# Gated delta rule of a two-block model: products of 128x128 replaced by products of single 64x64 chunk blocks, with a new order of the mixer's steps

## The edit

Squares keep only the two diagonal blocks: a tile of 128 rows by 64 columns per head, rows 0 to 63 one chunk and rows 64 to 127 the other. Each product of 128x128 becomes two of 64x64, one for each chunk, on alternating rows; drains, masks and decay tiles are half as wide. The transposes of L1 become products with an identity. W fills two banks, and a new copy reads both. `DENSE_ORDER` and the four `MIX` strings are new, with the same number of steps of each chain.

```diff
-DENSE_ORDER = [8, 9, 10, 11, 0, 1, 12, 13, ...
+DENSE_ORDER = [0, 1, 8, 9, 10, 11, 12, 13, ...
 MIX = {
...
     "POOL": (
-        "MNUNUKDDDDDKDDDDDKDDDXDDKDDDDDFFXFF"
+        "MNNUUKDDDDDKDDDDDKDDXDDDKDDDDDFFXFF"
...
-                "Y": [5], "Z": [4, 5], "ZT": [4], "W": [5], "U": [4],
+                "Y": [5], "Z": [4, 5], "ZT": [4], "W": [4, 5], "U": [4],
...
-        d_QK = r.take(u=3, h=4, n=P)
+        d_QK = r.take(u=3, h=4, n=CHUNK)
...
-        d_decay = after_conv.take(h=4, n=P)
-        d_M = after_conv.take(h=4, n=P)
-        d_inv = after_conv.take(h=4, n=P)
-        d_invT = after_conv.take(h=4, n=P)
-        d_Y = after_conv.take(h=4, n=P)
+        d_decay = after_conv.take(h=4, n=CHUNK)
+        d_M = after_conv.take(h=4, n=CHUNK)
+        d_inv = after_conv.take(h=4, n=CHUNK)
+        d_invT = after_conv.take(h=4, n=CHUNK)
+        d_Y = after_conv.take(h=4, n=CHUNK)
...
+            chunks = [slice(CHUNK * c, CHUNK * c + CHUNK) for c in range(2)]
...
                 for n, h in enumerate(heads(g)):
-                    mm = pe.matmul(at(acc, n), ident[0:8, h:h + 1].to_broadcast([8, P]),
-                                   gc_rows[0:8, t, :], start=True, stop=True)
+                    for rows in chunks:
+                        mm = pe.matmul(at(acc, n, HD)[rows], ident[0:8, h:h + 1].to_broadcast([8, CHUNK]),
+                                       gc_rows[0:8, t, rows], start=True, stop=True)
...
+            def d_blocks(acc, left, right):
+
+                for n in range(4):
+                    for chunk in chunks:
+                        mm = pe.matmul(at(acc, n, HD)[chunk], left(n)[chunk], right(n)[chunk], start=True, stop=True)
+                return mm
...
-                for n in range(4):
-                    mm = turn(at(acc, n), d_invT[:, n])
-                mm.then_inc(fills(L, ("L1", t, g)), 1)
+                d_blocks(acc, lambda n: d_invT[:, n], lambda n: cst("ident_chunk")).then_inc(fills(L, ("L1", t, g)), 1)
...
-                for n in range(4):
-                    mm = pe.matmul(at(acc, n), d_C[:, n], d_inv[:, n], start=True, stop=True)
-                mm.then_inc(fills(L, ("Y", t, b, g)), 1)
+                d_blocks(acc, lambda n: d_C[:, n], lambda n: d_inv[:, n]).then_inc(fills(L, ("Y", t, b, g)), 1)
...
-                for n in range(4):
-                    mm = pe.matmul(at(acc, n), d_Y[:, n], d_invT[:, n], start=True, stop=True)
-                mm.then_inc(fills(L, step, 0), 1)
+                d_blocks(acc, lambda n: d_Y[:, n], lambda n: d_invT[:, n]).then_inc(fills(L, step, 0), 1)
                 acc = claim(L, step, 1)
-                for n in range(4):
-                    mm = pe.matmul(at(acc, n), d_invT[:, n], d_Y[:, n], start=True, stop=True)
-                mm.then_inc(fills(L, step, 1), 1)
+                d_blocks(acc, lambda n: d_invT[:, n], lambda n: d_Y[:, n]).then_inc(fills(L, step, 1), 1)
...
             def d_ut(L, t, g):
                 acc = claim(L, ("U", t, g))
                 for n, h in enumerate(heads(g)):
-                    mm = pe.matmul(at(acc, h - 4 * g, HD), d_invT[:, n], at(d_tok[:, t, 2], h, HD),
-                                   start=True, stop=True)
+                    for chunk in chunks:
+                        mm = pe.matmul(at(acc, h - 4 * g, HD)[chunk], d_invT[chunk, n],
+                                       at(d_tok[:, t, 2], h, HD)[chunk], start=True, stop=True)
...
-                        mm = pe.matmul(at(acc, h, HD), d_QK[:, (2 * t + g) % 3, n], at(d_tok[:, t, 0], h, HD),
-                                       start=True, stop=True)
+                        for chunk in chunks:
+                            mm = pe.matmul(at(acc, h, HD)[chunk], d_QK[chunk, (2 * t + g) % 3, n],
+                                           at(d_tok[:, t, 0], h, HD)[chunk], start=True, stop=True)
...
             def grid(acc):
-                return v(acc[:, :], a=4, b=P)
+                return v(acc[:, 0:256], a=4, b=CHUNK)
...
-                tt(d_C, d_M, cst(f"below{b}").unsqueeze(1).to_broadcast([P, 4, P]), ALU.mult)\
+                tt(d_C, d_M, cst(f"below{b}").unsqueeze(1).to_broadcast([P, 4, CHUNK]), ALU.mult)\
```

More of the change, by code:

```diff
@@ L224, in takes @@
     return s[0] in TAKES[engine]
-DENSE_ORDER = [8, 9, 10, 11, 0, 1, 12, 13, 14, 15, 16, 17, 18, 19, 20, 21, 2, 3, 4, 5, 6, 7, 22, 23, 24, 25, 26, 27]
+DENSE_ORDER = [0, 1, 8, 9, 10, 11, 12, 13, 14, 15, 16, 17, 18, 19, 20, 21, 22, 23, 2, 3, 4, 5, 6, 7, 24, 25, 26, 27]
 MIX = {
     "PE": (
-        "FFFFFFFFFFQQFFFFFFMFQQMUQUUUUDUTTUUFADDAAFDAADAAFDAFDAFDAFDAFDAFDFDAAFDAFDAAFDADFDDDDAAFDADFDAAF"
-        "DADFDAAFDADAADAADAAFDAFDAFDFDFDDDADDXFDADXFAXDFDADAXXDFDAFDADAAFDADFDAAFDADDDDAAFDADFDAAFDADFDAA"
-        "ADADAAFDAFDFDFDFDFDFDDXFXFXFXXFFX"
+        "FFFFFFFFMFFFFFMQQFUFFFQQFQUUDUUUDDUUDDTAATAAFDAADAADAFDAFDAFDAFDAAFDAFDAAFDAFDAAFDAFDDAADADFDAAD"
+        "FDADFDAADAAFDAADFDAFDAFDFDFDFDFDDXDDFDXFDXFDXXDFDADFDFDADFDAFDAFDAAFDADFDDADADFDADFAAFDADFDAAFDA"
+        "DFDAADADFDAADAADADAFDXAFXFXFXXFFX"
     ),
     "ACT": (
-        "FWCFWFCWFCWFWQQCFWMMFFCQQWCUUUQUUUTDTWUUFADDWAAAAAAFWDADAFWADAFWDAFWAADAFWAADAFDDWAADDDAFWAADDAW"
-        "AADAAADAAFAAFWDAFWDFDWDDDDAAFWDADAADFWADAAAFDWADAAFWDDAAADDDAFWAADDAFAAADAAADAFDFDDDXX"
+        "FWFWMMFWFCWFCFCWQQCWFUCFQQWCFUQUWDUUUDDUUWTAATAADAADAAAFDWAAFDWAAAFDWAAAFDWAAAFDWADAADDDAFAAWDDA"
+        "FAAWDAAAADFWADFWDFWDFDWDDDFWDDFWDAFDWADAFWADAAFWDADADDDAFAAAFDDAAAFDADAADAAADAAADADAXX"
     ),
     "DVE": (
-        "CWCWCCWCCWWCMWMCCMCCMNQWCDNNWFNDWDDFWADAWDWADWADWADDWADDDWAADWADDAWDAWDDWXADADXDXWADXXXDWXADADWD"
-        "AWDAADDDWADDADDFFDFXFXFXFXXFXF"
+        "WMWMCWCCWCCMCCWMWCCCNQNDNNCCDWDWDWFDAAFWDAWDAWDAWDAWDAADDDWADWDADWADWDWDXWDXDDXWXXXDXWADADWDAWDA"
+        "WDDADDADAADFDAFDDAFXFXFXFXXFXF"
     ),
     "POOL": (
-        "MNUNUKDDDDDKDDDDDKDDDXDDKDDDDDFFXFF"
+        "MNNUUKDDDDDKDDDDDKDDXDDDKDDDDDFFXFF"
     ),
@@ L465, in shape_constants @@
     add("causal", np.concatenate([np.zeros((P, P)), np.where(j > i, NEG, 0.0)], 1))
+    r, q = i % CHUNK, np.arange(CHUNK)[None, :]
     for b in (1, 2, 4, 8, 16, 32):
-        add(f"below{b}", -1.0 * ((i // (2 * b) == j // (2 * b)) & (j % (2 * b) >= b) & (i % (2 * b) < b)))
+        add(f"below{b}", -1.0 * ((r // (2 * b) == q // (2 * b)) & (q % (2 * b) >= b) & (r % (2 * b) < b)))
+    add("decay_mask", np.where(q >= r, 0.0, NEG))
+    add("ident_chunk", 1.0 * (q == r))
     same = i // CHUNK == j // CHUNK
-    add("decay_mask", np.where((j >= i) & same, 0.0, NEG))
     add("tri", 1.0 * (i <= j))
@@ L1450, in d_products @@
                 for pl in range(2):
-                    for par_ in range(2):
-                        rows = slice(64 * par_, 64 * par_ + 64)
-                        mm = pe.matmul(at(accs[par_], pl), at(d_kT, pl)[rows], at(src, pl)[rows],
-                                       start=True, stop=True)
-                        if pl == 1:
-                            mm.then_inc(fills(L, step, par_), 1)
+                    for chunk in chunks:
+                        for par_ in range(2):
+                            rows = slice(64 * par_, 64 * par_ + 64)
+                            mm = pe.matmul(at(accs[par_], pl, HD)[chunk], at(d_kT, pl)[rows, chunk],
+                                           at(src, pl)[rows, chunk], start=True, stop=True)
+                            if pl == 1 and chunk is chunks[1]:
+                                mm.then_inc(fills(L, step, par_), 1)
+            def d_blocks(acc, left, right):
[3 more added lines that the diff above has]
+                return mm
             def d_first(L, t, g):
@@ L1490, in d_zt @@
                 pe.wait_ge(*drained(L, ("Y", t, 32, g)))
-                for n in range(4):
-                    mm = pe.matmul(at(acc, n), d_Y[:, n], d_invT[:, n], start=True, stop=True)
-                mm.then_inc(fills(L, ("ZT", t, g)), 1)
+                d_blocks(acc, lambda n: d_Y[:, n], lambda n: d_invT[:, n]).then_inc(fills(L, ("ZT", t, g)), 1)
             def d_wt(L, t, g):
-                acc = claim(L, ("W", t, g))
-                pe.wait_ge(*drained(L, ("ZT", t, g)))
+                step = ("W", t, g)
+                accs = [claim(L, step, c) for c in range(2)]
                 pe.wait_ge(*kw_done(L, 2 * t + g + 1))
-                stand_alone()
                 for n, h in enumerate(heads(g)):
                     par_, pl = n // 2, n % 2
-                    mm = pe.matmul(at(acc, pl)[64 * par_:64 * par_ + 64], at(d_w, h - 4 * g, HD), d_invT[:, n],
-                                   start=True, stop=True)
-                mm.then_inc(fills(L, ("W", t, g)), 1)
+                    for c, chunk in enumerate(chunks):
+                        mm = pe.matmul(at(accs[c], pl, HD)[64 * par_:64 * par_ + 64], at(d_w, h - 4 * g, HD)[chunk],
+                                       d_invT[chunk, n], start=True, stop=True)
+                        if n == 3:
```

(22 more changed lines are left out.)

## The computation

```python
def chunk_gated_delta_rule(q, k, v, g, beta):
    ...
    q, k, v, g, beta = (to_chunks(t) for t in (q, k, v, g, beta))   # chunks of 64 tokens
    gc = jnp.cumsum(g, axis=-1)
    ...
    decay_mat = jnp.exp(jnp.where(causal, gc[..., :, None] - gc[..., None, :], -jnp.inf))
    m = jnp.where(strict, jnp.einsum('bnhid,bnhjd->bnhij', k_beta, k) * decay_mat, 0.0)
    t_inv = lax.linalg.triangular_solve(eye + m, ...)               # inverse of a 64x64 triangle
    w = t_inv @ (k_beta * jnp.exp(gc)[..., None])
    u = t_inv @ v_beta
    qk = jnp.einsum('bnhid,bnhjd->bnhij', q, k) * decay_mat
    def step(state, xs_c):
        v_new = u_c - w_c @ state
        o_c = q_c @ state + qk_c @ v_new
        state = state * gl[..., None, None] + jnp.einsum('bhcd,bhce->bhde', k_c, v_new)
    ...
```

## The kernel as it stood

| | |
|---|---|
| time, median of 3 runs | 2174.08 us |
| the profiled execution's own time | 2180.93 us |
| its span in the profile | 2179.1 us |
| TensorE matrix work, busy | 2083.8 us, 96% |
| TensorE weight loads, busy | 1957.7 us, 90% |
| VectorE busy | 1201.3 us, 55% |
| ScalarE busy | 878.1 us, 40% |
| GpSimd busy | 207.4 us, 10% |
| share of TensorE in the chain that ended last | 90% |
| granted TensorE clock, mean | 0.986 |
| DMA | 320.55 MB, mean 147 GB/s |

### Profiler output for the unedited kernel

The page is one execution under the profiler, slowest core; times in us unless marked ns, Lnnn a source line. Parts: engine busy times, 40 slices in busy tenths (PEclk is TensorE's granted clock), DMA queues, the critical chain, the costliest instruction groups (busy, mean ns, idle before and its releaser), DMA issues.

```text
span 2179.1 us, 35763 instructions
## 1 busy us (share of the span) xinstructions
PE 2083.8 (96%) x15420; PEld 1957.7 (90%) x15420; DVE 1201.3 (55%) x1507; ACT 878.1 (40%) x1260; POOL 207.4 (10%) x234
## 2 busy tenths in 40 slices
PE   5999999999979999999999999999999999999998
PEld 4999989899869998899998899899988999988997
DVE  4475354574355556754635555555577545445554
ACT  3444125443134345643422443434456443314443
POOL 0300013000100000411211000000004111110000
PEclk9999999999989999999999999999999999999999
DMA  5455444454445654332234556566554332234654
GB/s 186 143 174 167 143 163 159 142 175 155 135 145 178 190 190 144 122 112 78 78 98 136 152 181 190 160 188 187 182 154 130 108 97 65 92 123 148 193 179 140
DMA packets 347571, 320.55 MB, mean 147 GB/s; under 512 B 9899, under 2 KB 317592, under 8 KB 347416
## 3 DMA queue, kind: packets, MB, share of 16 engines
q1 hardware_dynamic: 345640, 317.79, 46.1%
q10 hardware_dynamic: 1776, 0.48, 0.1%
HBM read 317.20 MB, written 1.05 MB: 146 GB/s over the span
## 4 chain that ended last, share of the span: by engine, by line
PE 90%; DVE 5%; DMA 2%; ACT 1%; issue 1%; POOL 0%; ACTq 0%; SPq 0%; DVEq 0%; POOLq 0%
PE banks L1051 23%; PE banks L1052 23%; PE banks L1053 23%; PE banks L1046 9%; PE banks L1072 2%; PE banks L1473 2%; PE banks L1081 1%; DVE ring_low L1871 1%; PE banks L1481 1%; PE banks L1485 1%; DVE scratch L1871 1%; ACT ring_high L1590 1%; DVE hT_low L1871 1%; DMA pos_i<-in_positions 1%; PE banks L1203 0%
## 5 line engine op out<-in xcount | busy, mean ns | idle before, releaser
L1871 DVE TENSOR_TENSOR ring_low<-ring,ring_high 128x2048 fp32r<-128x2048 f32 x272 | 624.5, 2297 | 411.8 <-ACT ring_high L1590 410.4
L1051 PE MATMUL banks<-h_high,ring_high 128*128 128x256 f32 x2752 | 787.8, 286 | 9.8 <-DVE hT_low L1871 9.8
L1052 PE MATMUL banks<-hT_low,ring_high 128*128 128x256 f32 x2752 | 779.2, 283 | 0.0
L1053 PE MATMUL banks<-h_high,ring_low 128*128 128x256 f32 x2752 | 779.1, 283 | 0.0
L1590 ACT ACTIVATE ring_high<-ring 128x2048 fp32r<-128x2048 f32 x272 | 518.7, 1909 | 236.9 <-PE banks L1053 129.2
L1051 PEld LDWEIGHTS banks<-h_high,ring_high 128*128 128x128 f32 x2752 | 528.2, 192 | 15.0 <-issue 12.8
L1052 PEld LDWEIGHTS banks<-hT_low,ring_high 128*128 128x128 f32 x2752 | 528.5, 192 | 1.2
L1053 PEld LDWEIGHTS banks<-h_high,ring_low 128*128 128x128 f32 x2752 | 528.2, 192 | 0.0
L1590 ACT ACTIVATE scratch<-banks 128x512 f32<-128x512 f32 (+3 forms) x302 | 138.7, 483 | 362.9 <-PE banks L1053 133.6
L1051 PE MATMUL banks<-ring_high,h_high 128*128 128x256 f32 (+1 forms) x768 | 239.0, 311 | 5.8 <-DVE hT_low L1871 3.5
L1052 PE MATMUL banks<-ring_low,h_high 128*128 128x256 f32 (+1 forms) x768 | 233.2, 304 | 0.0
(11 more groups left out here) (182 smaller groups left out, 1938.0 us busy)
## 6 DMA issues: line engine op xcount, KB each, us to landing
ring<-in_w_in SPq DMA_DIRECT2D x122, 1024.0 KB, 5.0
ring<-in_ffn_w_gu SPq DMA_DIRECT2D x176, 512.0 KB, 4.7
ring<-in_ffn_w_down SPq DMA_DIRECT2D x44, 1024.0 KB, 4.9
ring<-in_w_out SPq DMA_DIRECT2D x16, 1024.0 KB, 5.0
ring<-in_w_branch SPq DMA_DIRECT2D x12, 1024.0 KB, 4.9
ring<-in_w_br_mla SPq DMA_DIRECT2D x4, 1024.0 KB, 5.0
ring<-in_w_br_fox SPq DMA_DIRECT2D x4, 1024.0 KB, 5.1
ring<-in_w_br_dn SPq DMA_DIRECT2D x4, 1024.0 KB, 5.1
```

The lines of the kernel that those rows point to most:

```text
L1051: pe.matmul(acc, lhs[0], rhs[0], start=start, stop=False)
L1052: pe.matmul(acc, lhs[0], rhs[1], start=False, stop=False)
L1053: return pe.matmul(acc, lhs[1], rhs[0], start=False, stop=stop)
L1871: return dve.tensor_tensor(o, i0, i1, op)
```

## A guess before measuring

The prediction took TensorE to bound the kernel in the mixers, where the change acts. From 2174 us it took 39 us for cheaper sets and 3 us for the new order, giving 2132 us, with a range of 2112 to 2153 us.

## Timing with the edit

Change in run time: -1.3%.

The change takes the kernel from 2174.47 us (median of 4 runs, 2173.5 to 2178.9) to 2146.89 us (4 runs, 2144.97 to 2148.15). The ratio is 0.9868, 95% interval 0.9851 to 0.9886: 27.6 us faster. Measured once more on another occasion it took 2145.33 us against 2178.92 us, ratio 0.9849 (0.9835 to 0.9863). The forecast was 2132 us with a range of 2112 to 2153 us.

The account below looks back on a forecast made before the run.

Parts of the forecast that it names:

- cheaper sets of products: Over two layers and four units, 136 changed sets at 0.61 us in place of 0.90 us, saving 39 us.
- the new order: In the mixer stretches, where TensorE idles only 7 us: 3 us allowed for earlier releases.
- the bound: In the three mixer stretches TensorE is busy 512.8 of 520 us; narrower drains and masks shorten nothing by themselves.
- sets that take 0.75 us: Case for the changed sets: pairs hardly overlap, and the saving is 20 us.
- the price of a set: A changed set takes 0.61 us, as the state update's eight 64x64 products do, against 0.90 us: 0.29 us saved.
- The sets U, IN and R1: Eight sets of each over two layers and four units, counted among the 136 that save 0.29 us a set.
- put at nothing: L1, QK, K1 and W were cheaper before, so no saving was counted for them.
- The strongest way to the other side: D steps packed closer than their drains allow: a 1.1 us wait at each of 40 Y sets, 44 us, ending at 2176.

## Looking back

### Why the prediction came out as it did

The kernel became 27.6 us faster (33.6 us in a second measurement) where 42 us were forecast: 39 from cheaper sets of products and 3 from the new order. The direction and the bound were right, and both measurements lie inside the stated range; the sum was too high. That the range held is in part luck: its upper end allowed for sets that take 0.75 us because their products hardly overlap, and that did not happen. What used up the room was a cost ahead of the sets and a loss by the order.

**The main cause.** The gain comes from the blocks, that is from doing two 64x64 products, one for each chunk, in place of one of 128x128, and it needs neighbours on different tiles of the array. With the new blocks and the old order the kernel took 2139.72 us against 2175.78 us, 36 us less. With the whole change, but the block products of the inverse done chunk after chunk and not in turn, it took 2173.21 us, level with the kernel before within 0.25%, although its order cost only some 5 us. A lone set of 16 loads then takes 0.89 us, against 0.90 us for four full products and 0.61 us with alternation, and it pays a price ahead of its first load on top (below): in the inverse, halved products that do not alternate buy nothing. The Trainium skill says in TensorEngine Tiling (Array Packing), section Key Properties, that different tiles can load weights and multiply in parallel; by that rule, neighbours on different tiles overlap, and the trace agrees (0.61 us against 0.89 us).

Different rows are not the condition. The state update's eight products, from which the forecast took its price, all read the same 64 rows and alternate between the two output halves (partitions 0 to 63 and 64 to 127), and they take 0.61 us too. The query and key sets, which pass over all four pairings of a row half and an output half and write two banks, take 0.39 us for as many loads. In the order that took 0.89 us neighbours share both halves.

**The bound.** The forecast held that TensorE's time sets the length of the mixers, and that narrower copies and masks on the other engines shorten nothing. TensorE was busy for 98% of the mixers' windows before and after, and its waits add up to 88 us in the profile before and 89 us after, which fits; no run made the copies narrower by themselves.

**The mis-sized term: the price of a set.** The forecast took 0.61 us for a changed set, 0.29 us less than before, from the state update's set of the same shape. The sets do take 0.61 us from their first load to the next load. What was left out stands ahead of the first load: after a dense step, a run of full-size products, the first 64x64 load starts 0.33 us later, not 0.12 us. A Y set (one step of the inverse, alone between dense steps) therefore costs 0.82 us, and saves 0.08 us and not 0.29. Over the 48 sets that stand alone (40 Y and 8 of the last step, ZT) this is 10 us less than forecast. Only where small sets follow each other is the entry shared: a Z step with its two sets fell from 1.80 to 1.29 us, 0.07 us short of the forecast, or 2 us over 32 of them. The price was measured by itself: 80 added 64x64 products between full-size ones cost the kernel before 35.7 us, 0.446 us each, for loads of 0.19 us. Counted in the weight loads of the two traces, a load of at most 64 rows or 64 columns comes right after a larger one 150 times in the changed kernel, 80 times before. The Trainium skill states in TensorEngine Tiling (Array Packing), section Key Properties, that changing the tiling mode drains TensorE; the trace is in line with it, with 0.21 us more at an entry from a dense step.

**The other sets.** The sets U, IN and R1 (the products with the inverse, with the scores, and of the decay rows) were taken at 0.90 us before and took more: U fell from 1.04 to 0.61 us, R1 from 1.08 to 0.61 us, so these 24 sets gave some 3 us more than forecast. The key, query and W products and the L1 transposes were put at nothing. By busy time, the key and query products fell from 11.2 to 7.6 us and W from 5.3 to 3.8 us, some 5 us in all. The L1 sets became dearer: 0.61 us and an entry of 0.21 us, where four transposes took 0.39 to 0.45 us, which costs some 3 us over eight.

**The new order.** The forecast allowed a gain of 3 us. The order costs: side by side the whole change took 2145.33 us and the blocks with the old order 2140.61 us, with intervals that overlap slightly. The difference goes with the granted clock: 0.987 on average against 0.989, which is worth 4.6 us, and span times granted clock is 2116 us for both. In the profiles of the whole change 10 us at the start of the D chain run at the lower level (0.50, 1.2 GHz), in those of the old order none there; that these are the cause was not tested. With the old products the new order cost 18.5 us, of which up to 8 us may belong to a wait added for that kernel. The strongest way to the other side that was named, waits from D steps packed too closely, showed in that kernel alone, and only in part apart from the added wait: 6.5 us on GpSimd's masks.

So the terms stand thus: 39 forecast for the sets, less 10 for the entries of single sets, less 2 for those of the Z steps, plus 3 for U, IN and R1, plus 5 and less 3 for the sets put at nothing, gives 32 us, beside 36 and 38 us measured for the blocks with the old order: some 5 us stay unexplained. Less 5 for the order gives 27 us, beside 27.6 and 33.6 us measured for the whole change.

### What to carry to other kernels

Price a set of small products from the load before it to the load after it, in the surroundings where it will stand: the same 16 loads cost 0.82 us alone between full-size products and 0.47 us as the second of a pair. Small products pay when neighbours use different tiles, four in turn better than two in this kernel (0.39 against 0.61 us a set, the former into two banks), and when the sets come in runs. When a change brings both a new kind of work and a new order, time each half, side by side, and look at the granted clock of each run: here the order took back some 5 of about 36 us, all of it by the clock.

### What the runs showed of the hardware

Two 64x64 products on different rows, written to different partitions of one PSUM bank, do overlap: a set of eight takes 0.61 us in turn and 0.89 us one chunk after the other. Products on the same rows that alternate between the two output halves take 0.61 us as well, and eight that pass over all four tiles, into two banks, 0.39 us. Going from full-size products to a single 64x64 one and back costs 0.446 us, about as much as two full 128x128 float32 products (0.90 us for four). Executions of one kernel differ mostly by the granted clock: 13 runs of the kernel before span 2170.8 to 2179.1 us at 0.992 to 0.986, and span times clock stays within 2149 to 2155 us.
